# A differential-attention layer in float32: moving part of the softmax combination between ScalarE, VectorE and GpSimd, and one step later

## The chip, the cores and the metric

One core of a Trainium2 chip runs the whole kernel as one program. The metric is the device time of one execution in microseconds (us), here the median over runs. Beside it stands a profile of one execution, with the start and duration of each instruction on TensorE (PE), VectorE (DVE), ScalarE (ACT), GpSimd (POOL) and the queue of SyncE (SP).

## The reference

One transformer layer with 2048 sample tokens and 128 prompt tokens, model width 1024, all in float32. Four heads of differential attention stand beside a gated short convolution. The part that matters here, for the sample tokens (2048 queries, 2176 keys: 2048 of their own and 128 of a cache):

```python
def one(qblk):
    s = jnp.einsum('bqhmd,bkhmd->bhmqk', qblk, k).astype(jnp.float32) * scale
    p = jax.nn.softmax(s, axis=-1)
    a = p[:, :, 0] - lam * p[:, :, 1]
    return jnp.einsum('bhqk,bkhe->bqhe', a.astype(v.dtype), v)
```

Each head has two score maps m = 0, 1. Both get a softmax, the second is multiplied by -lam, and their sum `a` weighs the values. The projections ahead of it and the norm, gates and output matmul behind it don't change.

## The kernel before, in words

The kernel has three stages: projections (to about 885 us of the profile), attention, and output. The change is in attention.

**Tiles and steps.** 4 heads x 16 blocks of 128 queries are 64 tiles, numbered n (`NT` = 64). Tile n is scored in step n = 4·it + t. Each engine runs its own hand-ordered program; semaphores connect them. The first two or three rounds of four steps are written out, the rest are a hardware loop with a body of four steps, and a few drain steps follow.

**A step has four phases p = 0..3.** In phase p TensorE computes the scores of map m = p // 2 against the 1024 keys of half c = p % 2, into one of two pairs of PSUM banks (L839). VectorE takes the negated row maximum (L1494), ScalarE the exponential with that bias and a row sum (L1154), into `e0[t]` (map 0, four buffers) or `e1[b]` (map 1, two buffers, b = t % 2). TensorE may overwrite the pair when its exponential is done. The 128 cache keys of both maps go to PSUM bank 4 in phase 1, with a reduction (L1518) in phase 2 and two exponentials (L1143) in phase 3. Each row thus has three pieces (`PIECES`: columns 0 to 1024, 1024 to 2048, 2048 to 2176) for each map, each with its own maximum.

**Factors.** At the end of a step VectorE takes the minimum of the negated maxima of each map (L1514), and ScalarE computes the factor of each piece, exp(own maximum - common maximum), in two activations of three elements (L1169). In phase 0 of the next step VectorE multiplies factors and sums (L1502), adds them (L1506) and takes the reciprocal (L1510). GpSimd waits for that reciprocal, multiplies it by (1, -lam) (L644), and by the factors (L646): six coefficients per row, `stt[:, b, 7, :]`.

**Combination of a tile**, e0 = c0·e0 + c1·e1 piece by piece, in place in `e0[t]`. Columns 0 to 1024: ScalarE scales e1 (`scale_first`, L1128), then VectorE does the rest (`combine`, L1476), in phase 2 of the next step (`S_COMB` = 1), behind the reduction of the cache scores. Columns 1024 to 2176: GpSimd, with a scaling of e1 (L650) and one of e0 (L653) for each of the three parts of `PARTS`, and two adds (L659).

**Transposes and products.** `S_TR` = 2 steps after its scores a tile is transposed in 17 blocks of 128 keys (L820, five groups). ScalarE evacuates four groups (L1103), VectorE the group with g = 3 (`tr_dve`, L1469). Then two tiles at a time are multiplied by the values (L828): 9 key blocks in one step, 8 in the other, `S_PV` = 4 steps behind. `att_out` and `att_store` bring the result out. Each float32 matmul of a product is two instructions.

**What releases what.** `a_ready` (VectorE's part combined) and `a1_ready` (GpSimd's part) gate the transposes and the reuse of `e0` and `e1`. VectorE executes in order: within phase 0 the reduction, the copy of `tr_dve`, then L1502, L1506, L1510. SyncE loads keys, queries and values ahead; the values of the next head wait for the last product of the old one. In the drain VectorE also runs `prompt_maps` (the prompt's own softmax) and splits the output weights (`wo_lo`).

## Time and profile before

| | |
|---|---|
| median of 3 runs | 1815.59 us (1812.12 to 1816.68) |
| the profiled execution | 1812.12 us, its span 1810.3 us |
| mean granted TensorE clock | 0.973 of 2.4 GHz |
| TensorE busy | 1684.4 us (93%) |
| VectorE busy | 1044.8 us (58%) |
| ScalarE busy | 789.7 us (44%) |
| GpSimd busy | 753.8 us (42%) |

The busy shares are means over three stages with different limits; the attention stage runs from about 886 to 1570 us and has to be read by itself. A duration of an instruction holds what it waits for inside the engine; consecutive instructions of one engine can overlap by some hundredths of a us in the record, so distances from start to start are used where a chain is added up.

### The profile page before, as it was taken

To read this page: it belongs to the slowest core of one execution; us is meant where nothing else is said; L and a number is where in the kernel's file an instruction comes from. 1 tells how busy PE (TensorE), PEld (TensorE's weight loads), DVE (VectorE), ACT (ScalarE), POOL (GpSimd) and SP (SyncE) were. 2 spreads that over 40 slices of the span, in tenths; PEclk is the share of its full clock that TensorE was granted. 3 is DMA by queue.
4 is the path that set the end of the run, shared out by engine and by line. 5 is a ranking of instruction groups with operands and counts; after the bars stand their busy time and mean duration, and the time that the engine had idled before them with its cause. 6 is when DMAs were issued, how large, how long until landed. Compare 5 with 4: busy or idle time off the path is not lost.

```text
span 1810.3 us, 25375 instructions
## 1 busy us (share of the span) xinstructions
PE 1684.4 (93%) x8526; PEld 1465.4 (81%) x8526; DVE 1044.8 (58%) x1393; ACT 789.7 (44%) x1659; POOL 753.8 (42%) x807
## 2 busy tenths in 40 slices
PE   4899999989999999999589999999999999669999
PEld 1688888879989989999468888888888888558889
DVE  2552887862242322422577777777777777465653
ACT  4562333330010100100288888888888888321110
POOL 0001888860000000000188888888888888200000
PEclk7899999999999999999899999999999999779999
DMA  9962222331020120200541141114011110455441
...
DMA packets 131474, 163.69 MB, mean 90 GB/s; under 512 B 10464, under 2 KB 119776, under 8 KB 130272
## 3 DMA queue, kind: packets, MB, share of 16 engines
...
q8 instruction: 27, 0.44, 0.1%
...
## 4 chain that ended last, share of the span: by engine, by line
PE 76%; DVE 10%; DMA 4%; issue 4%; SPq 2%; ACT 2%; ACTq 1%; POOL 1%; DVEq 0%; POOLq 0%
PE ps L688 38%; PE ps L839 11%; PE ps L914 10%; PE ps L828 9%; PE ps L820 4%; DVE stt L1494 3%; DVE e L1476 2%; PE ps L752 1%; DMA wad<-in_w_ada 1%; PE ps L897 1%; DMA worw<-in_w_out 1%; DVE w L1260 1%; DMA raw<-in_w_in 1%; DVE stt L1518 1%; DMA spill_cv<-scr 1%
## 5 line engine op out<-in xcount | busy, mean ns | idle before, releaser
L688 PE MATMUL ps<-hT,w 128*128 128x448 f32 (+1 forms) x3360 | 688.1, 365 | 12.6 <-DVE w L1260 12.6
L688 PEld LDWEIGHTS ps<-hT,w 128*128 128x128 f32 x3360 | 623.1, 188 | 70.9 <-issue 27.1
L1494 DVE TENSOR_REDUCE stt<-ps 128x1 f32<-128x1024 f32 x256 | 312.6, 1221 | 133.8 <-PE ps L839 131.7
L839 PE MATMUL ps<-kb,qb 128*128 (+1 forms) x1280 | 331.9, 390 | 46.4 <-ACT e L1154 23.6
L1154 ACT ACTIVATE e<-ps,stt 128x1024 f32<-128x1024 f32 x256 | 285.5, 1115 | 139.5 <-DVE stt L1494 139.3
L839 PEld LDWEIGHTS ps<-kb,qb 128*128 128x128 f32 x1280 | 204.3, 191 | 85.5 <-issue 38.2
L828 PE MATMUL ps<-at,vb 128*128 128x256 f32 x1088 | 272.2, 380 | 0.0
L644 POOL TENSOR_TENSOR stt<-stt,lamc 128x2 f32<-128x2 f32 x64 | 12.5, 195 | 579.0 <-DVE stt L1510 579.0
L828 PEld LDWEIGHTS ps<-at,vb 128*128 128x128 f32 x1088 | 203.7, 190 | 35.9 <-issue 0.2
L650 POOL TENSOR_TENSOR e<-e,stt 128x512 f32<-128x512 f32 (+1 forms) x192 | 218.5, 1138 | 5.0
L914 PE MATMUL ps<-mix,wo 128*128 128x448 f32 (+1 forms) x960 | 204.1, 372 | 7.2 <-DVE mix L1564 7.2
L914 PEld LDWEIGHTS ps<-mix,wo 128*128 128x128 f32 x960 | 180.8, 191 | 27.3 <-DVE mix L1564 7.6
L659 POOL TENSOR_TENSOR e<-e 128x512 f32<-128x512 f32 (+1 forms) x128 | 179.1, 1418 | 0.0
L820 PE MATMUL ps<-cst,e 128*128 128x128 f32 x1088 | 168.1, 276 | 8.0 <-DVE at L1469 7.3
L1065 ACT ACTIVATE scr<-ps 128x448 f32<-128x448 f32 (+1 forms) x40 | 20.8, 532 | 346.4 <-PE ps L688 346.4
L820 PEld LDWEIGHTS ps<-cst,e 128*128 128x128 f32 x1088 | 137.4, 143 | 38.2 <-DVE at L1469 7.7
L653 POOL TENSOR_TENSOR e<-e,stt 128x512 f32<-128x512 f32 (+1 forms) x192 | 160.4, 835 | 0.0
L1331 DVE RECIPROCAL qx<-qx 128x448 f32<-128x448 f32 (+1 forms) x40 | 114.8, 2870 | 54.3 <-ACT qx L1030 54.2
L613 POOL TENSOR_TENSOR qx<-qx,scr 128x448 f32<-128x448 f32 (+1 forms) x40 | 45.7, 1143 | 202.6 <-DVE qx L1335 200.6
L1103 ACT ACTIVATE at<-ps 128x512 f32<-128x512 f32 (+1 forms) x256 | 124.2, 512 | 12.8 <-PE ps L820 12.7
L1476 DVE SCALAR_TENSOR_TENSOR e<-e,stt 128x1024 f32<-128x1024 f32 x64 | 111.9, 1748 | 6.0 <-ACT e L1128 6.0
L688 PE MATMUL ps<-w,hT 128*128 128x512 f32 x408 | 99.9, 404 | 14.0 <-DVE hT L1307 14.0
...
## 6 DMA issues: line engine op xcount, KB each, us to landing
...
```

Source lines behind the costliest of these rows:

```text
L650: pool.tensor_tensor(e1[:, b, k0:k1], e1[:, b, k0:k1], stt[:, b, 7, 3 + c:4 + c].to_broadcast([P, k1 - k0]), ALU.mult)\
L653: pool.tensor_tensor(e0[:, t, k0:k1], e0[:, t, k0:k1], stt[:, b, 7, c:c + 1].to_broadcast([P, k1 - k0]), ALU.mult)\
L659: add = pool.tensor_tensor(e0[:, t, k0:k1], e0[:, t, k0:k1], e1[:, b, k0:k1], ALU.add)
L688: mm = pe.matmul(out, slot_of(l, j), rhs_of(r, j), start=(i == 0 and j == 0), stop=(i == 2 and j == DJ - 1))
L820: mm = pe.transpose(trbank(g)[:, i * P:(i + 1) * P], e0[:, t, (j0 + i) * P:(j0 + i + 1) * P], ident)
L828: mm = pe.matmul(ps[:, 7, b * 2 * P:(b + 1) * 2 * P], vb[:, js[i]], at[:, b, 0, js[i], :], start=(half == 0 and i == 0), stop=(half == 1 a ...
L839: mm = pe.matmul(out[:, c0 - k0:c1 - k0], qb[:, t, ver, m], keys, start=(ver == 0), stop=(ver == 1))
L914: mm = pe.matmul(ps[:, k % 4, 0:n], wo[:, o, l, j], mix[:, tg % 2, r, j, 0:n], start=(half == 0 and i == 0 and j == H), stop=(half == 1 an ...
L1103: act.activation(at[:, t // 2, 0, j0:j0 + cnt, (t % 2) * P:(t % 2 + 1) * P], trbank(g).rearrange("p (j q) -> p j q", j=cnt), ACT.Copy).the ...
L1154: act.activation(dst[:, c * 1024:(c + 1) * 1024], ps[:, 2 * c:2 * c + 2, :].rearrange("p c n -> p (c n)"), ACT.Exp, bias=stt[:, b, 0, 3 * ...
L1476: dve.scalar_tensor_tensor(e0[:, t, k0:k1], e0[:, t, k0:k1], stt[:, t % 2, 7, 0:1], e1[:, t % 2, k0:k1], ALU.mult, ALU.add).then_inc(a_rea ...
L1494: dve.tensor_reduce(stt[:, b, 0, 3 * m + c:3 * m + c + 1], ps[:, 2 * c:2 * c + 2, :].rearrange("p c n -> p (c n)"), AX.X, ALU.max, negate= ...
```

## The change

The stages of the pipeline move by one step: the combination to 2 steps behind the scores, transposes to 3, products to 5, stores to 7, and with the odd distance the halves of the products change places between even and odd steps. ScalarE's scaling of e1 is taken out. GpSimd scales all of e1 (pieces 0, 2, 1 in that order), and of e0 only columns 1024 to 2048, where it also does the add. VectorE combines columns 0 to 1024 in phase 0, now ahead of L1502, the copy of `tr_dve` and the reciprocal, and the 128 cache columns in phase 2, ahead of the cache reduction. VectorE also computes the difference of common and own maxima in phase 3, so that ScalarE needs one exponential of six elements where it had two of three.

```diff
--- before.py
+++ after.py
@@ -59,9 +59,8 @@
 ITS = H * QT // 4
 TGROUPS = [(0, 4), (4, 4), (8, 4), (12, 4), (16, 1)]
 PIECES = [(0, 1024), (1024, SAMPLE), (SAMPLE, KEYS)]
-PARTS = [(1, 1024, 1536), (1, 1536, SAMPLE), (2, SAMPLE, KEYS)]
-
-S_COMB, S_TR, S_PV, S_OUT = 1, 2, 4, 6
+
+S_COMB, S_TR, S_PV, S_OUT = 2, 3, 5, 7
 GATES = [(0, 3), (3, 3), (6, 2)]
 G0 = T - 3 * P
 
@@ -521,11 +520,11 @@
                         load_wo(1)
                     if it % 4 == 0 and t == 0 and head + 1 < H:
                         load_k(head + 1)
-                    if it % 4 == 0 and head > 0 and t == 2:
+                    if it % 4 == 0 and head > 0 and t == 3:
                         sp.wait_ge(pv_mm, 4 * it - 1)
                         load_v(head, 0)
-                    if it % 4 == 0 and head > 0 and t == 3:
-                        sp.wait_ge(pv_mm, 4 * it)
+                    if it % 4 == 1 and head > 0 and t == 0:
+                        sp.wait_ge(pv_mm, 4 * (it - 1))
                         load_v(head, 1)
                     if it + 1 < ITS:
                         load_q(t, (it + 1) // 4, ((it + 1) % 4) * 4 * P + t * P)
@@ -646,18 +645,16 @@
                 pool.tensor_tensor(three(stt[:, b, 7, :]), three(stt[:, b, 3, :]), bc(stt[:, b, 6, 2:4]), ALU.mult)\
                     .then_inc(coef_done, 1)
                 pool.wait_ge(coef_done, n + 1)
-                for c, k0, k1 in PARTS:
+                for c in (0, 2, 1):
+                    k0, k1 = PIECES[c]
                     pool.tensor_tensor(e1[:, b, k0:k1], e1[:, b, k0:k1],
                                        stt[:, b, 7, 3 + c:4 + c].to_broadcast([P, k1 - k0]), ALU.mult)\
                         .then_inc(e1_done, 1)
-                    pool.tensor_tensor(e0[:, t, k0:k1], e0[:, t, k0:k1],
-                                       stt[:, b, 7, c:c + 1].to_broadcast([P, k1 - k0]), ALU.mult)\
-                        .then_inc(e0_done, 1)
-                for i, (k0, k1) in enumerate(((1024, 1536), (1536, KEYS))):
-                    pool.wait_ge(e1_done, 3 * n + 1 + 2 * i)
-                    pool.wait_ge(e0_done, 3 * n + 1 + 2 * i)
-                    add = pool.tensor_tensor(e0[:, t, k0:k1], e0[:, t, k0:k1], e1[:, b, k0:k1], ALU.add)
-                add.then_inc(a1_ready, 1)
+                pool.tensor_tensor(e0[:, t, k0:k1], e0[:, t, k0:k1], stt[:, b, 7, 1:2].to_broadcast([P, k1 - k0]), ALU.mult)\
+                    .then_inc(e0_done, 1)
+                pool.wait_ge(e1_done, 3 * (n + 1))
+                pool.wait_ge(e0_done, n + 1)
+                pool.tensor_tensor(e0[:, t, k0:k1], e0[:, t, k0:k1], e1[:, b, k0:k1], ALU.add).then_inc(a1_ready, 1)
 
             for t in range(4):
                 factors(t, t)
@@ -808,8 +805,7 @@
 
                 j0, cnt = TGROUPS[g]
                 if g == 0:
-                    pe.wait_ge(a_ready, n + 1)
-                if g == 2:
+                    pe.wait_ge(a_ready, 2 * (n + 1))
                     pe.wait_ge(a1_ready, n + 1)
 
                 if g == 1:
@@ -855,16 +851,16 @@
                             pe.wait_ge(expc_done, n)
                         transposes(n - 1 - S_TR, (t - 1 - S_TR) % 4, 4)
                     if pv:
-                        half = t % 2
-                        b = t // 2
+                        half = 1 - t % 2
+                        b = 0 if t in (1, 2) else 1
                         if p == 1 - half:
-                            pe.wait_ge(s_v[half], (32 if half else 16) * ((it + 3) // 4))
+                            pe.wait_ge(s_v[half], (32 if half else 16) * ((it + (2 if t == 0 else 3)) // 4))
                             if half == 0:
-                                pe.wait_ge(t_act, 4 * (n - 3) + 3)
-                                wait(pe, att_evac, 2 * it - (2 if t == 0 else 1))
+                                pe.wait_ge(t_act, 4 * (n - 4) + 3)
+                                wait(pe, att_evac, 2 * it - (2 if t == 1 else 1))
                             else:
-                                pe.wait_ge(t_act, 4 * (n - 3))
-                                pe.wait_ge(t_dve, n - 3)
+                                pe.wait_ge(t_act, 4 * (n - 4))
+                                pe.wait_ge(t_dve, n - 4)
                         product(b, half, p)
                     if tr:
                         transposes(n - S_TR, (t - S_TR) % 4, p)
@@ -1122,13 +1118,7 @@
...
-            def scale_first(n, t):
-
-                act.wait_ge(coef_done, n + 1)
-                act.activation(e1[:, t % 2, 0:1024], e1[:, t % 2, 0:1024], ACT.Copy,
-                               scale=stt[:, t % 2, 7, 3:4]).then_inc(e1a_done, 1)
-
-            def step(it, t, sc=True, tr=True, tr_last=True, out=True, scale=True):
+            def step(it, t, sc=True, tr=True, tr_last=True, out=True):
                 n = 4 * it + t
                 b = t % 2
                 for p in range(4):
@@ -1137,7 +1127,7 @@
                         att_out(it, t)
                     if sc and p == 3:
                         act.wait_ge(mxc_done, n + 1)
-                        wait(act, a1_ready, n - 1)
+                        wait(act, a_ready, 2 * (n - 1))
                         for mc in range(2):
                             dst = e0[:, t] if mc == 0 else e1[:, b]
                             em = act.activation(dst[:, SAMPLE:KEYS], ps[:, 4, mc * P:(mc + 1) * P], ACT.Exp,
@@ -1149,7 +1139,9 @@
                         if p == 0:
                             wait(act, t_mm, 5 * (n - 3))
                         if p == 2:
-                            wait(act, a_ready, n - 1)
+                            wait(act, a_ready, 2 * (n - 1) - 1)
+                        if p == 3:
+                            wait(act, a1_ready, n - 1)
                         dst = e0[:, t] if m == 0 else e1[:, b]
                         act.activation(dst[:, c * 1024:(c + 1) * 1024],
                                        ps[:, 2 * c:2 * c + 2, :].rearrange("p c n -> p (c n)"), ACT.Exp,
@@ -1159,33 +1151,28 @@
                         tr_act(n - 1 - S_TR, (t - 1 - S_TR) % 4, 4)
                     if out and p == 0:
                         att_store(it, t)
-                    if scale and p == 1:
-                        scale_first(n - 1, (t - 1) % 4)
                     if tr and p < 3:
                         tr_act(n - S_TR, (t - S_TR) % 4, p)
                 if sc:
-                    act.wait_ge(gm_done, n + 1)
-                    for m in range(2):
-                        fm = act.activation(stt[:, b, 3, 3 * m:3 * m + 3], stt[:, b, 0, 3 * m:3 * m + 3], ACT.Exp,
-                                            scale=-1.0, bias=stt[:, b, 5, 2 + m:3 + m])
-                    fm.then_inc(f_done, 1)
+                    act.wait_ge(d_done, n + 1)
+                    act.activation(stt[:, b, 3, :], stt[:, b, 2, :], ACT.Exp).then_inc(f_done, 1)
 
...
@@ -1469,11 +1456,11 @@
                 dve.tensor_copy(at[:, t // 2, 0, j0:j0 + cnt, (t % 2) * P:(t % 2 + 1) * P],
                                 trbank(3).rearrange("p (j q) -> p j q", j=cnt)).then_inc(t_dve, 1)
 
-            def combine(n, t):
-
-                k0, k1 = PIECES[0]
-                dve.wait_ge(e1a_done, n + 1)
-                dve.scalar_tensor_tensor(e0[:, t, k0:k1], e0[:, t, k0:k1], stt[:, t % 2, 7, 0:1],
+            def combine(n, t, c):
+
+                k0, k1 = PIECES[c]
+                dve.wait_ge(e1_done, 3 * n + (1 if c == 0 else 2))
+                dve.scalar_tensor_tensor(e0[:, t, k0:k1], e0[:, t, k0:k1], stt[:, t % 2, 7, c:c + 1],
                                          e1[:, t % 2, k0:k1], ALU.mult, ALU.add).then_inc(a_ready, 1)
 
             def bc(x):
@@ -1495,12 +1482,14 @@
                                           ps[:, 2 * c:2 * c + 2, :].rearrange("p c n -> p (c n)"), AX.X, ALU.max,
                                           negate=True).then_inc(mx_done, 1)
 
-                    if p == 0 and tr_last:
-                        tr_dve(n - 1 - S_TR, (t - 1 - S_TR) % 4)
+                    if p == 0 and comb:
+                        combine(n - S_COMB, (t - S_COMB) % 4, 0)
                     if p == 0 and den:
                         dve.wait_ge(f_done, n)
                         dve.tensor_tensor(stt[:, 1 - b, 4, :], stt[:, 1 - b, 3, :], stt[:, 1 - b, 1, :], ALU.mult)\
                             .then_inc(fz_done, 1)
+                    if p == 0 and tr_last:
+                        tr_dve(n - 1 - S_TR, (t - 1 - S_TR) % 4)
                     if p == 0 and den:
                         dve.wait_ge(fz_done, n)
                         dve.tensor_reduce(stt[:, 1 - b, 5, 0:2], three(stt[:, 1 - b, 4, :]), AX.X, ALU.add)\
@@ -1513,12 +1502,15 @@
                         dve.wait_ge(mx_done, 4 * n + 4)
                         dve.tensor_reduce(stt[:, b, 5, 2:4], stt[:, b, 0, :].rearrange("p (m c) -> p m c", m=2), AX.X,
                                           ALU.min).then_inc(gm_done, 1)
+                        dve.wait_ge(gm_done, n + 1)
+                        dve.tensor_tensor(three(stt[:, b, 2, :]), bc(stt[:, b, 5, 2:4]), three(stt[:, b, 0, :]),
+                                          ALU.subtract).then_inc(d_done, 1)
+                    if p == 2 and comb:
+                        combine(n - S_COMB, (t - S_COMB) % 4, 2)
                     if sc and p == 2:
                         dve.wait_ge(s_ctx, n + 1)
                         dve.tensor_reduce(stt[:, b, 0, 2:6:3], ps[:, 4, 0:2 * P].rearrange("p (m k) -> p m k", m=2), AX.X,
                                           ALU.max, negate=True).then_inc(mxc_done, 1)
-                    if p == 2 and comb:
-                        combine(n - S_COMB, (t - S_COMB) % 4)
 
             for it in range(2):
                 for t in range(4):
```

## Rows read from the trace of the kernel before

**Rows 1.** Page: span; busy us, share and instructions by engine.

```profile
span 1810.3 us, 25375 instructions
...
PE 1684.4 (93%) x8526; PEld 1465.4 (81%) x8526; DVE 1044.8 (58%) x1393; ACT 789.7 (44%) x1659; POOL 753.8 (42%) x807
```

**Rows 2.** Stretches: us, busy us (count) per engine, granted clock, DMA.

```profile
905.00:923.00 18.00, 12.68 (x65) 8.94 (x65) 15.01 (x21) 16.16 (x38) 16.69 (x20) 1.00 0.86 183
923.85:1541.40 617.55, 596.61 (x3240) 502.69 (x3241) 477.98 (x661) 514.05 (x1169) 533.17 (x601) 1.00 0.17 46
```

**Rows 3.** Waits, 923 to 1541 us: us in total, times, longest.

```profile
POOL stt L644 <- DVE stt L1510: 75.0, 60, 3.1
...
PE ps L839 <- ACT e L1154: 15.6, 29, 0.6
```

**Rows 4.** Timeline, GpSimd: first and last of 61 multiplies L644, tiles 3 and 63.

```profile
928.33 0.20 POOL L644 TENSOR_TENSOR stt<-stt,lamc 128x2 f32<-128x2 f32 x1 [3.14 <-DVE stt L1510]
...
1542.72 0.20 POOL L644 TENSOR_TENSOR stt<-stt,lamc 128x2 f32<-128x2 f32 x1 [0.50 <-DVE stt L1510]
```

**Rows 5.** Chain of waits: start, us, TensorE pieces at their floor.

```profile
1104.00 1.38 PE ps L839 x8
...
1116.20 0.44 PE ps L820 x4
1116.63 0.93 PE ps L839 x4
1117.56 1.73 PE ps L828 x8
```

**Rows 6.** Timeline, GpSimd, one tile: start, us, engine, line, operation.

```profile
1123.06 0.20 POOL L644 TENSOR_TENSOR stt<-stt,lamc 128x2 f32<-128x2 f32 x1 [1.72 <-DVE stt L1510]
1123.33 0.20 POOL L646 TENSOR_TENSOR stt<-stt 128x6 f32<-128x6 f32 x1
1123.61 1.04 POOL L650 TENSOR_TENSOR e<-e,stt 128x512 f32<-128x512 f32 x1
...
1127.60 1.38 POOL L650 TENSOR_TENSOR e<-e,stt 128x128 f32<-128x128 f32 x1
1128.95 0.39 POOL L653 TENSOR_TENSOR e<-e,stt 128x128 f32<-128x128 f32 x1
1129.31 2.78 POOL L659 TENSOR_TENSOR e<-e 128x512 f32<-128x512 f32 x2
```

**Rows 7.** Timelines of VectorE, ScalarE and TensorE beside that tile.

```profile
1121.83 0.68 DVE L1469 COPY at<-ps 128x512 f32<-128x512 f32 x1
1122.42 0.16 DVE L1502 TENSOR_TENSOR stt<-stt 128x6 f32<-128x6 f32 x1
...
1122.81 0.17 DVE L1510 RECIPROCAL stt<-stt 128x2 f32<-128x2 f32 x1
...
1127.17 1.55 DVE L1476 SCALAR_TENSOR_TENSOR e<-e,stt 128x1024 f32<-128x1024 f32 x1
1128.65 1.21 DVE L1494 TENSOR_REDUCE stt<-ps 128x1 f32<-128x1024 f32 x1
...
1129.89 1.11 ACT L1154 ACTIVATE e<-ps,stt 128x1024 f32<-128x1024 f32 x1 [0.55 <-DVE stt L1494]
...
1131.24 1.18 PE L839 MATMUL ps<-kb,qb 128*128 x4 [0.57 <-ACT e L1154]
```

**Rows 8.** GpSimd, 128-column scalings by form; timelines in the fill.

```profile
L650 POOL TENSOR_TENSOR e<-e,stt 128x128 f32<-128x128 f32 x60 | 82.9, 1381 | 0.0
...
914.64 1.07 DVE L1502 TENSOR_TENSOR stt<-stt 128x6 f32<-128x6 f32 x1
...
912.90 2.78 POOL L659 TENSOR_TENSOR e<-e 128x512 f32<-128x512 f32 x2
```

**Rows 9.** Timeline, VectorE: first reduction of step 4, and the copy behind prompt_maps.

```profile
925.96 1.23 DVE L1494 TENSOR_REDUCE stt<-ps 128x1 f32<-128x1024 f32 x1 [3.71 <-PE ps L839]
...
1561.32 0.68 DVE L1469 COPY at<-ps 128x512 f32<-128x512 f32 x1
```

24 lines of the change are left out of this document (12 added, 12 removed).

## The prediction

> **What bounds the kernel now.** I read the busy shares of the page first [rows 1]: TensorE is busy 93% of the span, GpSimd 42%. The share of GpSimd misleads, since all its softmax work lies in one stage. The stretch view of that stage [rows 2] is 617.55 us for the steps of tiles 4 to 63 (64 tiles of 128 queries in all): TensorE 596.6 busy, GpSimd 533.2, at full granted clock (2.4 GHz). It was also full in the fill, 905 to 923, where TensorE was busy only 12.68 of 18 us, so I let the clock stand for a TensorE that idles more. Two engines are close to full, and the edit moves work onto the second. The waits [rows 3] say how close: GpSimd idles 75.0 us in 60 steps, 1.25 us each, always for the reciprocal L1510; TensorE waits 15.6 us for exponentials.
>
> GpSimd begins each tile with the multiply by lamc (L644). From tile 3, where the pipeline has filled, to tile 63 these are 60 intervals [rows 4]: (1542.72 - 928.33)/60 = 10.24 us per tile.
>
> TensorE's floor, from pieces of the chain of waits [rows 5]: 512-column scores 0.93 us per 4, transposes 0.44 per 4, product matmuls 1.73 per 8, the context scores 1.38 - 0.93 = 0.45. Per tile 4 x 0.93 + 0.45 + 17 x 0.11 + 17 x 0.216 = 9.71 us. So no more than 0.5 us per tile, some 30 us in all, can be won.
>
> GpSimd's chain for one tile [rows 6]: factors 1123.06 to 1123.61 = 0.55; four 512-wide scalings 3.99, or 1.00 each; the 128-wide one 1.35, where its twin takes 0.36; the two adds 2.78 for 1152 elements, 2.41 ns per element. In all about 9.0 of 10.24.
>
> **A lock between VectorE and GpSimd.** The 1.35 against 0.36 is the row that decides this case [rows 6]. Both read 128 columns of the same tiles. The slow one is issued while VectorE's combine L1476 runs, and both end together, at 1128.7 [rows 7]; so GpSimd stood still 0.99 us. It works the other way too: the combine took 1.55 here, issued at 1127.17 while a GpSimd scaling was in flight to 1127.60; from there on it needed 1.05 until the next reduction was issued at 1128.65. And even a 6-element multiply L1502, normally 0.16, took 1.07 when a GpSimd add was running [rows 8]. It ended at 915.71, when GpSimd's pair of adds did (912.90 + 2.78 = 915.68). Reductions from PSUM lie beside GpSimd work undisturbed. So VectorE instructions with two SBUF operands and GpSimd's instructions exclude each other, whole instruction by whole instruction. The Trainium skill (SBUF — State Buffer, Who interferes with whom) says of such a pair that whoever comes first holds the shared ports for its whole instruction; rows 7 and 8 agree, with 0.4 and 0.9 us of waiting, and what follows is built on these rows.
>
> **The change, part by part.**
>
> *ScalarE* loses scale_first (1024 columns) and one of two tiny exponentials. It had room; this is on no path that binds. Worth nothing by itself.
>
> *GpSimd.* Before: e1 and e0 scalings of 1152 columns each and an add of 1152. After: e1 scalings of 1024, 128, 1024, one e0 scaling of 1024, one add of 1024. A scaling costs (1.00 - 0.36)/384 = 1.66 ns per element, so 1024 columns 1.00 + 512 x 1.66 ns = 1.85. The add costs 1024 x 2.41 = 2.47; it now waits for the scaling just before it, 0.07 (a 0.20 factor multiply is followed after 0.27 to 0.28 [rows 6]). Sum 0.55 + 3 x 1.85 + 0.36 + 0.07 + 2.47 = 9.0, without any lock. It was 8.0 without its lock. Bounds for a 1024-wide scaling: 1.66 ns x 1024 = 1.70 from below, twice the 512-wide reported duration 1.04 = 2.1 from above. I take 1.85, from the two widths that the rows show. By the Trainium skill (GPSIMD Engine Reference, Performance versus the Vector engine) a two-input elementwise instruction takes about 2.6 cycles at 1.2 GHz, 2.17 ns per element. An estimate by that page would put the scalings at 2.22 each and the add at 2.22, 0.9 us more per tile and some 50 us more in all; the rows on the scalings contradict it (1.00 for 512), so it has no part in the sum.
>
> *VectorE.* The 1024-wide combine moves from phase 2 of the next step to phase 0 of the step after that, ahead of L1502 to L1510, whose reciprocal starts GpSimd on the next tile. A 128-wide combine comes in phase 2, and in phase 3 the difference tile (two small SBUF operands, so a party to the lock). Queued behind the combine on VectorE are the small chain, the copy L1469, and the next reduction from PSUM, on which ScalarE's exponential and TensorE's scores wait.
>
> The question is where GpSimd stands when the moved combine is issued. Let t = 0 be the release of the ports to it.
> - Combine, ports free: 1128.65 - 1127.60 = 1.05. Then copy, L1502, L1506, L1510: 1121.83 to 1122.98 = 1.15, and 0.08 to GpSimd's start [rows 6, 7]. GpSimd starts the next tile at 2.3.
> - GpSimd: factors to 2.85, e1 to 4.7, the 128-wide combine 0.1, e1 to 5.15, e1 to 7.0, e0 to 8.85, the add from about 9.0.
> - VectorE meanwhile: second reduction from 2.2 to 3.4, its exponential and the start of TensorE's fourth scores behind it (1129.89 to 1131.24, 1.35 [rows 7]) at 4.8. The scores take 0.93, their reduction ends at 7.0, the minimum at 7.2. Now the difference wants the ports and e0's scaling holds them to 8.85. So VectorE is free again at 9.0, reduces the next tile's first pair (1.15 in order), and issues the next combine at 10.15.
> - The add runs from about 9.0 to 11.5. The combine falls into its middle, and waits 1.3 us. GpSimd then has nothing left until that combine and the reciprocal are through.
>
> So the loop closes: the add, the combine, the small chain, and GpSimd's whole tile are one serial ring. Its length: 0.08 + 0.55 + 1.85 + 0.1 + 0.36 + 1.85 + 1.85 + 0.1 (stall by the difference) + 0.07 + 2.47 + 1.05 + 1.15 = 11.48 us per tile, against 10.24. The two stalls of 0.1 stand between 0 and the 0.99 of rows 6; they are for 128 and 6 elements instead of 1024, so near the lower end. The ring's lower bound is 11.48 - 0.2 - 3 x 0.15 = 10.8 (no small stalls, scalings at 1.70), the upper one 11.48 + 3 x 0.25 = 12.2 (scalings at 2.1); 11.2 to 12.1 is what I hold likely. Without the difference's wait the next scores would decide: TensorE starts them 2.2 or 3.1 us after the fourth (transposes 0.44, products 0.87 or 1.73, the scores themselves 0.93), so they end at 7.95 or 8.8, and the combine is issued 1.15 later, at 9.1 or 10.0, still inside the add, so the state holds itself.
>
> *Ends.* The first four steps gain nothing: VectorE waits 3.71 us at step 4 [rows 9] for TensorE, which waits there for its queries. From there the first combine adds 1.3 us. At the end one more step drains. GpSimd's last tile and prompt_maps decide: the copy L1469 at 1561.32 stands behind prompt_maps [rows 9], and the last combine now comes after these, 1.3 to 1.5 us, and then the transposes of the last tile, all five groups instead of the rest of them (3 us more); TensorE is earlier relative to the last reciprocal by 4 us since it idles in each step. I take +2, between -2 and +6. The output weights and all after it follow as before. SyncE's v loads move by a step with the products, at no cost: GpSimd's ring gives the loads more time, not less.
>
> Sum: 60 x (11.48 - 10.24) = 74.4; + 1.3 + 2 = **+78 us**. Against the profiled execution's own 1812.1 that is 1890; against the median 1815.6 of the runs it is 1893. I say 1892.
>
> **Rivals.**
> *A. The ring does not close, GpSimd runs without pause.* If the combine came before the add, in the e0 scaling, GpSimd would be held 1.0 and go on, with 9.0 + 1.0 + 0.2 = 10.2 per tile, as now: 1810 to 1820. It starts so in the fill, where GpSimd lags. Against it: L1502 follows the combine at once and is itself a two-operand instruction. It then waits for the add, 2.5 us, and the reciprocal with it, which ends GpSimd's lag. It decides if VectorE's next small instruction wins the ports from a GpSimd instruction that was already waiting.
> *B. Every other step escapes.* Step work alternates, 17 products being 9 and 8. If a short step brings the combine before the add (it must come 1.2 us earlier than I have it), one in two rings is cut: some 10.9 per tile, 1812 + 2 + 60 x 0.66 = 1854.
> *C. It gets faster.* The old combine stands in phase 2 in front of the fourth reduction, and TensorE's only idle (0.57 at a time) is behind it. With it gone a step could come down to TensorE's 9.71 and the 0.2 of loop turns, 9.95: 60 x -0.29 = -17, 1797. It needs GpSimd under 9.9, so no port stall from the large combine; that holds only if the 0.99 of rows 6 is something else than the lock. It stands in all steps: the slow scaling's mean over 60 is 1.381 [rows 8].
> *D. Several waits add up*: the 128-wide combine falls at the start of a 1.85 scaling and pushes the fourth reduction: over 12.3 per tile, above 1935.
>
> **How the numbers follow.** The ring 0.68, its own range 1812 + 3 + 60 x 0.96 = 1873 (11.2) to 1812 + 3 + 60 x 1.86 = 1927 (12.1); B 0.12; A 0.09; C 0.05; D 0.06. The range takes in B, and the ring's lower bound of 10.8 (1849), and leaves out A, C and D: 1848 to 1926. Faster than before by over 0.3% (5 us, about what a measurement of this kernel can tell from nothing) is C and a little of A, 0.06; within 0.3% most of A, 0.06; slower 0.88.
>
> **What the profile after would show.** Right: intervals of the lamc multiply at 11.3 to 11.8, alike from step to step; GpSimd idle 2.2 us per tile before it; the 1024-wide combine lasting 2 to 3 us; the difference lasting 1 to 2; TensorE's busy share in the stage 84%; the L1502 multiply short. Wrong: intervals at 10.2 with no idle on GpSimd (A), combines under 1.4 us (C), intervals alternating by over 1 us (B). My weakest step is the place of the combine in the add, which rests on a schedule laid out by hand from durations.

## The result: 1.045 times the time before

| | before | after |
|---|---|---|
| median of 4 runs each | 1816.03 us (1812.12 to 1816.68) | 1892.98 us (1891.60 to 1901.45) |
| ratio, 95% interval | | 1.0449 [1.0424, 1.0474] |
| the profiled execution, its span | 1812.12, 1810.3 us | 1895.10, 1893.3 us |
| 60 intervals of the lamc multiply, mean | 10.24 us [rows 4] | 11.51 us |

The kernel got slower by 77 us. The profiled executions stand 83.0 us apart, since the one of after is 2 us above its median and the one of before 4 below. All sums below are made against these 83.0.

The page of the changed kernel, its span and its first busy line, to be laid beside [rows 1]. Line numbers are now those of the changed kernel: L643 is the multiply by lamc, L650 the scalings of e1, L653 that of e0, L657 the add, L1463 the combine, L1489 the six-element multiply, L1456 the copy, L1499 the reciprocal, L1506 the difference, L1481 the reduction of scores; L835, L816 and L824 are TensorE's scores, transposes and products.

```profile
span 1893.3 us, 25309 instructions
PE 1703.5 (90%) x8526; PEld 1461.0 (77%) x8526; DVE 1166.0 (62%) x1521; ACT 721.4 (38%) x1531; POOL 749.7 (40%) x615
```

GpSimd is not busier (749.7 us against 753.8) although it scales 896 columns more per tile, 1.5 us: a port stall of 1 us, 128 columns of the add (0.3) and three instructions fewer stand against it. VectorE is busier by 121 us. Most of that is time inside instructions that wait. The stretch view, first the steps of the attention stage, then three short pieces that are read further down (columns as in [rows 2]):

```profile
933.00:1620.00 687.00, 612.41 (x3215) 496.24 (x3214) 588.27 (x774) 447.18 (x1045) 524.99 (x418) 0.99 0.15 41
...
1194.00:1196.50 2.50, 0.88 (x4) 0.38 (x3) 2.50 (x4) 1.63 (x4) 0.76 (x1) 1.00 0.15 52
1196.50:1201.50 5.00, 4.93 (x19) 4.14 (x20) 3.58 (x6) 2.53 (x4) 4.49 (x6) 0.66 0.00 0
1221.00:1226.00 5.00, 5.00 (x29) 4.39 (x30) 4.27 (x5) 3.29 (x6) 4.56 (x6) 1.00 0.00 0
```

TensorE is busy 612.41/687 = 89% of the stage, where it was 597/618 = 97% [rows 2]. The waits, over 923 to 1600 us, beside [rows 3]:

```profile
ACT e L1146 <- DVE stt L1481: 210.8, 230, 2.5
POOL stt L643 <- DVE stt L1499: 143.7, 59, 4.4
PE ps L816 <- DVE at L1456: 53.7, 44, 1.7
```

Two lines carry the result. GpSimd's wait for the reciprocal grew from 75.0 to 143.7 us, 1.25 to 2.4 us per tile. And there is a wait that [rows 3] has not: TensorE stands before its first transposes, 44 times, for VectorE's copy, 53.7 us.

Now the timeline, first of one tile and then, after the break, the lines in the next that the second route ends with:

```profile
1227.99 2.37 POOL L657 TENSOR_TENSOR e<-e 128x1024 f32<-128x1024 f32 x1
1230.39 1.28 DVE L1463 SCALAR_TENSOR_TENSOR e<-e,stt 128x1024 f32<-128x1024 f32 x1
1231.66 0.69 DVE L1456 COPY at<-ps 128x512 f32<-128x512 f32 x1
1232.69 0.20 POOL L643 TENSOR_TENSOR stt<-stt,lamc 128x2 f32<-128x2 f32 x1 [2.33 <-DVE stt L1499]
1233.25 4.11 POOL L650 TENSOR_TENSOR e<-e,stt 128x1024 f32<-128x1024 f32 x3
1235.61 1.90 DVE L1463 SCALAR_TENSOR_TENSOR e<-e,stt 128x128 f32<-128x128 f32 x1
1237.32 1.94 POOL L653 TENSOR_TENSOR e<-e,stt 128x1024 f32<-128x1024 f32 x1
1239.28 0.17 DVE L1506 TENSOR_TENSOR stt<-stt 128x6 f32<-128x6 f32 x1
1239.40 2.38 POOL L657 TENSOR_TENSOR e<-e 128x1024 f32<-128x1024 f32 x1
1240.59 2.27 DVE L1463 SCALAR_TENSOR_TENSOR e<-e,stt 128x1024 f32<-128x1024 f32 x1
1242.86 0.68 DVE L1456 COPY at<-ps 128x512 f32<-128x512 f32 x1
1243.60 0.66 PE L816 MATMUL ps<-cst,e 128*128 128x128 f32 x4 [1.70 <-DVE at L1456]
1243.89 0.20 POOL L643 TENSOR_TENSOR stt<-stt,lamc 128x2 f32<-128x2 f32 x1 [2.10 <-DVE stt L1499]
...
1250.60 2.37 POOL L657 TENSOR_TENSOR e<-e 128x1024 f32<-128x1024 f32 x1
1252.06 1.23 DVE L1481 TENSOR_REDUCE stt<-ps 128x1 f32<-128x1024 f32 x1 [1.43 <-PE ps L835]
1253.20 1.27 DVE L1463 SCALAR_TENSOR_TENSOR e<-e,stt 128x1024 f32<-128x1024 f32 x1
1254.47 0.68 DVE L1456 COPY at<-ps 128x512 f32<-128x512 f32 x1
```

*First route, the forecast ring.* GpSimd's tile runs without a gap from 1232.69 to 1241.78, 9.09 us. The combine issued at 1240.59 falls into the add and ends at 1242.86, 1.08 us after it: 1.2 us of its 2.27 are waiting. Then come the multiply, the copy, the sum and the reciprocal, and GpSimd starts again 2.10 us after its add. 9.09 + 2.10 = 11.19 us.

*Second route, not forecast.* TensorE's first transposes need the bank that the copy empties. The copy ends at 1243.54, the transposes start at 1243.60, and TensorE, in its order, is then at work without a wait until the scores are there whose reduction starts at 1252.06, 8.5 us later. Reduction, combine and the next copy follow, which ends at 1255.15: 11.61 us from copy to copy. In that step the combine (1253.20) comes 0.2 us after the add's end (1250.60 + 2.37) and does not wait at all; in the step shown first it is 0.03 us. So VectorE is here behind TensorE, not behind GpSimd, and GpSimd's idle time is longer again (2.33 in the step shown first).

The two routes take turns. The reason lies in TensorE's order: the product matmuls are spread unevenly. The stretch view of the two intervals that begin with the multiplies at 1232.69 and 1243.89, for the product line L824 alone, has 10 of them in the first and 24 in the second:

```profile
1232.69:1243.89 11.20, 2.65 (x10) 1.89 (x10) 1.00 0.12 35
1243.89:1255.50 11.61, 5.83 (x24) 4.46 (x24) 1.00 0.08 23
```

By the pieces of [rows 5] that is some 8.2 and 11.2 us of work for TensorE, an estimate, since the intervals are cut at GpSimd's starts and not at TensorE's. In the light interval it has time to wait 1.7 us for the copy; in the heavy one it has none, and the next copy comes late.

The 60 intervals repeat, four at a time, as 11.40, 11.19, 11.61, 11.19, apart from six of them that are 13.0 to 13.5. By these numbers the 83.0 us come from:

| | us |
|---|---|
| ring's own length, 60 x (11.19 - 10.24) | 57 |
| second route longer than the ring, 15 x 0.21 + 15 x 0.42 | 9.5 |
| six long intervals, where the clock was lower | 10.0 |
| start of tile 3: 930.94 against 928.33 | 2.6 |
| after tile 63's multiply: 83.0 - (1621.50 - 1542.72) | 4.2 |

The rows add up to 83.3; the last interval is 11.18 where the second row takes 11.61.

*The long intervals.* The granted clock over each of the six is 0.87, and 1.00 over all the others. The stretches above show one of them. TensorE waited 1.69 us for the copy, and after it the granted clock is 0.66 over 5 us, so about two thirds of these at the lower level, 1.2 GHz, though TensorE was busy 4.93 of the 5. After an equal wait at 1220.99 it stays at 1.00, 2.4 GHz. The same eight scores matmuls after the one and the other, in the timeline of TensorE:

```profile
1196.57 0.66 PE L816 MATMUL ps<-cst,e 128*128 128x128 f32 x4 [1.69 <-DVE at L1456]
1196.98 2.31 PE L835 MATMUL ps<-kb,qb 128*128 x8
...
1220.99 0.66 PE L816 MATMUL ps<-cst,e 128*128 128x128 f32 x4 [1.70 <-DVE at L1456]
1221.41 1.61 PE L835 MATMUL ps<-kb,qb 128*128 x8
```

The small instructions by shape, mean ns of one behind the comma:

```profile
L1463 DVE SCALAR_TENSOR_TENSOR e<-e,stt 128x128 f32<-128x128 f32 x60 | 109.8, 1830 | 0.0
L1463 DVE SCALAR_TENSOR_TENSOR e<-e,stt 128x1024 f32<-128x1024 f32 x60 | 108.5, 1809 | 0.0
L1506 DVE TENSOR_TENSOR stt<-stt 128x6 f32<-128x6 f32 x60 | 15.4, 256 | 2.1
```

The 128-wide combine takes as long as the 1024-wide one. It is issued at 1235.61 within GpSimd's third e1 scaling and has to let all of it pass. Alone it takes 0.3 us (0.33 at the last tile). The Trainium skill (SBUF — State Buffer, Who interferes with whom) states of a VectorE instruction with two inputs in SBUF that the engine which issues first has the shared ports for its whole instruction, and that the order decides and not the shape of the operation; this row agrees, with 1.5 us of waiting for 128 columns.

### The profile page after: what moved, and what is told of

Read it like the earlier page. It is cut to its first block, busy times and chain, and to the rows that moved or that the text cites. A ratio compares the mean times of both kernels' runs of the same rounds, so it can differ in the third digit from the quotient of the medians.

```text
span 1893.3 us, 25309 instructions
## 1 busy us (share of the span) xinstructions
PE 1703.5 (90%) x8526; PEld 1461.0 (77%) x8526; DVE 1166.0 (62%) x1521; ACT 721.4 (38%) x1531; POOL 749.7 (40%) x615
## 4 chain that ended last, share of the span: by engine, by line
PE 69%; DVE 17%; issue 5%; DMA 4%; SPq 3%; ACT 1%; POOL 1%; DVEq 0%; ACTq 0%; POOLq 0%
PE ps L685 37%; PE ps L910 10%; PE ps L835 8%; DVE e L1463 8%; PE ps L824 8%; PE ps L816 4%; DVE stt L1481 2%; DVE at L1456 1%; PE ps L749 1%; DMA scr<-in_xT 1%; PE ps L893 1%; DMA worw<-in_w_out 1%; DMA spill_cv<-scr 1%; DMA qb<-spill_q 1%; DVE stt L1512 1%
## 5 line engine op out<-in xcount | busy, mean ns | idle before, releaser
L835 PE MATMUL ps<-kb,qb 128*128 (+1 forms) x1280 | 336.9, 394 | 49.5 <-ACT e L1146 30.9
L1481 DVE TENSOR_REDUCE stt<-ps 128x1 f32<-128x1024 f32 x256 | 312.3, 1221 | 95.0 <-PE ps L835 94.6
L824 PE MATMUL ps<-at,vb 128*128 128x256 f32 x1088 | 279.4, 388 | 9.2 <-ACT atto L1107 9.2
L835 PEld LDWEIGHTS ps<-kb,qb 128*128 128x128 f32 x1280 | 206.5, 193 | 86.0 <-ACT e L1146 39.5
L643 POOL TENSOR_TENSOR stt<-stt,lamc 128x2 f32<-128x2 f32 x64 | 12.6, 197 | 653.9 <-DVE stt L1499 653.9
L650 POOL TENSOR_TENSOR e<-e,stt 128x1024 f32<-128x1024 f32 (+1 forms) x192 | 262.9, 1398 | 5.0
L824 PEld LDWEIGHTS ps<-at,vb 128*128 128x128 f32 x1088 | 209.4, 196 | 47.9 <-issue 9.7
L816 PE MATMUL ps<-cst,e 128*128 128x128 f32 x1088 | 175.1, 279 | 59.9 <-DVE at L1456 59.3
L1463 DVE SCALAR_TENSOR_TENSOR e<-e,stt 128x1024 f32<-128x1024 f32 (+1 forms) x128 | 227.6, 1778 | 0.0
L816 PEld LDWEIGHTS ps<-cst,e 128*128 128x128 f32 x1088 | 130.2, 141 | 114.2 <-DVE at L1456 83.8
L657 POOL TENSOR_TENSOR e<-e 128x1024 f32<-128x1024 f32 x64 | 152.6, 2384 | 9.2
L653 POOL TENSOR_TENSOR e<-e,stt 128x1024 f32<-128x1024 f32 x64 | 125.1, 1954 | 0.0
```

The source lines that it names most:

```text
L650: pool.tensor_tensor(e1[:, b, k0:k1], e1[:, b, k0:k1], stt[:, b, 7, 3 + c:4 + c].to_broadcast([P, k1 - k0]), ALU.mult)\
L653: pool.tensor_tensor(e0[:, t, k0:k1], e0[:, t, k0:k1], stt[:, b, 7, 1:2].to_broadcast([P, k1 - k0]), ALU.mult)\
L657: pool.tensor_tensor(e0[:, t, k0:k1], e0[:, t, k0:k1], e1[:, b, k0:k1], ALU.add).then_inc(a1_ready, 1)
L816: mm = pe.transpose(trbank(g)[:, i * P:(i + 1) * P], e0[:, t, (j0 + i) * P:(j0 + i + 1) * P], ident)
L824: mm = pe.matmul(ps[:, 7, b * 2 * P:(b + 1) * 2 * P], vb[:, js[i]], at[:, b, 0, js[i], :], start=(half == 0 and i == 0), stop=(half == 1 a ...
L835: mm = pe.matmul(out[:, c0 - k0:c1 - k0], qb[:, t, ver, m], keys, start=(ver == 0), stop=(ver == 1))
```

## The experiments

Two theories stood at the start. **The ring**: add, combine, small chain and GpSimd's tile in series set the step. **Rival, load**: GpSimd is simply the fuller engine with its longer instructions, and its 2.1 us of idle time are slack that anything may use. Later a **second route** through the copy and TensorE, and a **third** through whatever small VectorE instruction waits for the ports, had to be told apart from the ring. Edits are against the changed kernel unless said otherwise. "Interval" is the mean over the 60 of the lamc multiply in the profiled execution, and each ratio is to the kernel before, measured again beside that run. Line numbers in the rows of a run are those of its own kernel.

### Order on VectorE

**copy_first**: the copy before the combine.

```
-   combine(n - S_COMB, (t - S_COMB) % 4, 0)
    tr_dve(n - 1 - S_TR, (t - 1 - S_TR) % 4)
+   combine(n - S_COMB, (t - S_COMB) % 4, 0)
    six-element multiply, sum, reciprocal
```

> The changed kernel, in phase 0 only the copy of the transposes moved ahead of the combine; the reciprocal stays behind it. Two rings: the ring through TensorE is cut, the one through GpSimd is shorter by the copy's 0.6: 10.6 us per tile where it was 11.2 to 11.6, some 1835 to 1860 us. Rival copy alone: all of the loss comes back, 1810 to 1825. Rival load alone: no change, 1885 to 1900. The steps of 13.2 us with a slower granted clock should be gone, as TensorE's wait of 1.7 us for the copy is.

Measured: 1845.64 us, 1.0164 [1.0142, 1.0186], interval 10.71, alike from step to step. In the timeline:

```profile
1303.38 1.91 DVE L1463 SCALAR_TENSOR_TENSOR e<-e,stt 128x1024 f32<-128x1024 f32 x1
...
1312.54 2.38 POOL L657 TENSOR_TENSOR e<-e 128x1024 f32<-128x1024 f32 x1
1316.54 0.20 POOL L643 TENSOR_TENSOR stt<-stt,lamc 128x2 f32<-128x2 f32 x1 [1.63 <-DVE stt L1499]
```

The copy (0.6 us) left the ring: idle 1.63, and 9.09 + 1.63 = 10.72 is the interval. TensorE's wait for the copy is 14.7 us, 0.5 at most, where it was 53.7 and up to 1.7, and there is no long interval. One exchange of two lines gives 47 of the 77 us back, although the combine still waits for the add (1.91 for 1.05). The ring is 0.48 shorter and not 0.60: the sum waits for the multiply's result, which the copy used to cover, and from the start of the multiply to that of the sum it is still 0.19 us, where it was 0.67 with the copy between them. It agrees with the table above: ring 60 x (11.19 - 10.71) = 29, second route 9.5, clock 10, in sum 48.

**recip_first**: multiply, sum and reciprocal before the combine, the copy last.

```
+   six-element multiply, sum, reciprocal
    combine(n - S_COMB, (t - S_COMB) % 4, 0)
    tr_dve(n - 1 - S_TR, (t - 1 - S_TR) % 4)
-   six-element multiply, sum, reciprocal
```

> The changed kernel, in VectorE's phase 0 only the order altered: reduction, L1489 multiply, sum, reciprocal, then the 1024-wide combine, then the copy of the transposes. Two rings (mine): the ring through GpSimd (its tile 9.1 us, then combine and reciprocal 2.1) is cut, the ring through TensorE (copy, transposes of group 1, scores, reduction, combine, copy: 11.4 us in every other step) stays. GpSimd's idle of 2.1 us falls under 1; some 10.5 to 11.0 us per tile, 1840 to 1870 us. Rival copy alone (the whole loss is TensorE waiting for the late copy): no change, 1885 to 1900. Rival load alone (GpSimd's longer work, whatever the order): no change, 1885 to 1900.

Measured: 1921.45 us, 1.0572 [1.0553, 1.0590], interval 11.91. Missed, in direction too. The idle time of GpSimd did fall to 0.49 us, and every other interval is 10.60, so the ring was cut. But the copy now stands behind sum and reciprocal as well, so the second route is longer, near 12.0, and TensorE waits 2.0 us at a time. The clock falls more often: 24 of 60 intervals are 13.4 or more, with a granted clock of 0.87 or 0.88 over each. The waits shown are one of an interval of 12.05, after which the clock stays at 1.00, and one of an interval of 13.47. In the timeline and in the stretch view:

```profile
1300.93 0.66 PE L816 MATMUL ps<-cst,e 128*128 128x128 f32 x4 [2.00 <-DVE at L1456]
1323.59 0.66 PE L816 MATMUL ps<-cst,e 128*128 128x128 f32 x4 [2.02 <-DVE at L1456]
1324.01 2.28 PE L835 MATMUL ps<-kb,qb 128*128 x8
```

```profile
1300.00:1305.00 5.00, 4.07 (x25) 3.63 (x26) 4.00 (x6) 2.42 (x5) 4.84 (x6) 1.00 0.00 1
1325.00:1330.00 5.00, 5.00 (x20) 4.05 (x19) 3.46 (x3) 3.14 (x7) 4.86 (x5) 0.69 0.00 0
```

**all_first**: multiply, copy, sum and reciprocal before the combine.

```
+   six-element multiply; tr_dve(...); sum, reciprocal
    combine(n - S_COMB, (t - S_COMB) % 4, 0)
-   tr_dve(...); six-element multiply, sum, reciprocal
```

> The changed kernel, in phase 0 everything (multiply, copy, sum, reciprocal) ahead of the 1024-wide combine. Two rings: both are cut. What is left is GpSimd's serial work with one port stall of about 1.0, 10.1 to 10.4 us per tile, 1805 to 1835 us, GpSimd almost never idle. Rival copy alone: 1810 to 1825 too, but then recip_first does not gain. Rival load alone: 1885 to 1900.

Measured: 1874.33 us, 1.0312 [1.0289, 1.0334], interval 11.15: 11.04 to 11.13, apart from two of 12.3. Missed: I had taken both routes out and the ring stayed.

```profile
1320.85 2.36 POOL L657 TENSOR_TENSOR e<-e 128x1024 f32<-128x1024 f32 x1
1321.79 1.45 DVE L1487 TENSOR_TENSOR stt<-stt 128x6 f32<-128x6 f32 x1
1324.04 1.28 DVE L1463 SCALAR_TENSOR_TENSOR e<-e,stt 128x1024 f32<-128x1024 f32 x1
1324.18 1.20 POOL L643 TENSOR_TENSOR stt<-stt,lamc 128x2 f32<-128x2 f32 x1 [0.97 <-DVE stt L1497]
```

The multiply of six elements is issued at 1321.79, within the add, and lasts until the add's end at 1323.21. It takes the combine's place in the ring, and the copy behind it is late as before. Then the combine, issued 0.14 before GpSimd's two-element multiply, holds that one for 1.0 us. 9.09 + 1.0 + 0.97 = 11.1. It is the reason that rival A had against itself: what is put in front of the combine is a party to the lock too.

This run also bears on the clock. TensorE waits 1.7 us for the copy in every other interval, 30 times, as in the changed kernel, and the clock fell in only two of them:

```profile
1300.51 0.66 PE L816 MATMUL ps<-cst,e 128*128 128x128 f32 x4 [1.76 <-DVE at L1456]
...
1302.00:1307.00 5.00, 5.00 (x19) 4.04 (x18) 2.82 (x4) 3.38 (x7) 4.84 (x6) 0.66 0.00 0
```

So a wait of this length doesn't decide it alone.

### Load on GpSimd

**pool_plus**: one more scaling of 512 columns per tile, on a buffer that nothing reads.

```
+   pool.tensor_tensor(vpad[:, 0:4] (512 columns), vpad[:, 4:8],
+                      stt[:, b, 7, 3:4].to_broadcast([P, 512]), ALU.mult)
    for c in (0, 2, 1):
```

> The changed kernel plus one GpSimd scaling of 512 columns on an unused buffer in each tile, 1.0 us, right behind the factors. Two rings: GpSimd's idle of 2.1 us before each tile is no slack, since it is part of the ring. Each interval grows from 11.35 to about 12.2 and the idle stays at 2.1: 1893 + 50 to 60 = 1940 to 1955 us. If the idle were slack (rival copy alone): it falls to 1.1 us and the time stays, 1890 to 1900. Rival load alone: 60 x 1.0, as mine, but with the idle unexplained.

Measured: 1976.49 us, 1.0888 [1.0868, 1.0908], interval 12.76. Slack would have taken the instruction for nothing. GpSimd's idle time before L644 stayed (121.9 us in 53 waits, 2.3 each; it was 2.4), so no part of it was free. The first two intervals, each with the ring's own 2.10 us of idle, are 12.18, that is 11.19 + 0.99: the 1.00 us of a 512-column scaling, in full. Then TensorE's waits for the copy reach 3.4 us, the granted clock of the stage is 0.90, and 11.8 goes in turn with 13.4 and 14.1, 28 of them, so the ring is seen by itself in these two alone. Per interval it is 12.76 - 11.51 = 1.25 us more, 75 us in 60. The intervals under 12.9 have a mean of 11.86 against 11.32, which is 32 of these, and the long ones bring the other 43.

**act_scale**: ScalarE scales the first 1024 columns of e1 again, as before the change.

```
-   for c in (0, 2, 1):
+   for c in (2, 1):
+   act.activation(e1[:, t % 2, 0:1024], e1[:, t % 2, 0:1024], ACT.Copy, scale=stt[:, t % 2, 7, 3:4])
```

> The changed kernel, but the scaling of e1's first 1024 columns is back on ScalarE (phase 1 of the next step), so GpSimd's chain is 9.1 - 1.85 = 7.2 us; order and depth as changed. Two rings: the ring through GpSimd is 9.3 and binds no more, the one through TensorE (copy behind the combine) stays at about 11.4 in every other step, the others go to 9.5 to 10.0. Mean 10.6, some 1830 to 1860 us. Rival load alone (GpSimd's longer work is the whole cost): all comes back or more, 1795 to 1815. Rival GpSimd's ring alone: the same.

Measured: 1868.57 us, 1.0306 [1.0277, 1.0336], interval 11.00: 10.56, 11.41 and 11.6. GpSimd has 1.85 us less, so a ring of 9.3 is what the first theory gives; the long steps stand at 11.41 to 11.6 all the same. That is the second route, now bare. The short steps, 10.56 instead of the expected 9.5 to 10, put the total above what was expected by 9 us; in them the difference waits for the end of the add, 0.61 to 0.63 us for 0.17.

**act_copy_first**: act_scale and copy_first together. Both routes out.

> As act_scale, and in phase 0 the copy moved ahead of the 1024-wide combine. Two rings: neither binds, TensorE's own work of 9.7 to 9.8 us per tile does, with small stalls: 9.9 to 10.1 per tile, 1792 to 1806 us, faster than the kernel before. If some third wait through VectorE takes over (the small multiply L1489 waiting for a GpSimd add), 10.2 to 10.7 and 1812 to 1845.

Measured: 1850.79 us, 1.0196 [1.0175, 1.0217], interval 10.74. Missed. GpSimd idles 3.6 us per tile (210.3 in 59 waits), TensorE hardly waits for the copy, and still the step is not shorter than with copy_first alone. In the timeline the difference, which cost nothing in the changed kernel, now falls into GpSimd's work:

```profile
1303.60 2.09 DVE L1515 TENSOR_TENSOR stt<-stt 128x6 f32<-128x6 f32 x1
1305.62 1.21 DVE L1490 TENSOR_REDUCE stt<-ps 128x1 f32<-128x1024 f32 x1
```

**act_copy_two_exps**: the same, and the difference tile undone: two tiny exponentials on ScalarE again, no subtraction on VectorE.

```
-   dve.tensor_tensor(three(stt[:, b, 2, :]), bc(stt[:, b, 5, 2:4]), three(stt[:, b, 0, :]), ALU.subtract)
-   act.activation(stt[:, b, 3, :], stt[:, b, 2, :], ACT.Exp)
+   for m in range(2):
+       act.activation(stt[:, b, 3, 3*m:3*m+3], stt[:, b, 0, 3*m:3*m+3], ACT.Exp, scale=-1.0, bias=...)
```

> act_copy_first, and the difference tile is undone too (two exponentials of three elements on ScalarE as before, no difference on VectorE). In act_copy_first the difference waits 1.5 to 1.9 us for the ports in front of the next reduction, with 10.7 us per tile. Third route through VectorE (mine now): 9.9 to 10.2 per tile, 1795 to 1815 us. Rival (the rest of the loss is the 128-wide combine, or ScalarE's scaling): no change, 1845 to 1855 us.

Measured: 1825.25 us, 1.0051 [1.0037, 1.0066], interval 10.32: 9.79 in turn with 10.9. The 26 us against act_copy_first are the third route; it lay in the short intervals, 10.72 before and 9.79 now. Neither length is to be held against the floor of 9.71 from [rows 5], which is a mean: the intervals of 10.9 have 24 product matmuls and those of 9.79 have 10, so TensorE's own work is some 11.2 and 8.2 us. It is 19.4 in two steps, which take 20.7, and the kernel before, whose intervals alternate too (10.8 and 9.5 to 9.9), takes 20.5.

**two_exps**: the difference undone in the changed kernel, alone.

> The changed kernel with only the difference tile undone. By its profile the difference mostly takes 0.17 us, its mean is 0.26, so it holds nothing up there: 1883 to 1900 us, no change. By the prediction's schedule, in which it waited 1.65 us but inside the ring's slack, also no change. Rival (it is what delays VectorE, in the changed kernel too): 1850 to 1875 us.

Measured: 1896.98 us, 1.0461 [1.0438, 1.0484], interval 11.50. No change, as expected. The same six elements are worth 0 here and 26 us there: a stall costs by what is queued behind it, and in the changed kernel the difference mostly takes 0.17 us and lies ahead of nothing that is late. Seven intervals are long here, 13.1 us at a granted clock of 0.87.

**pool_halves**: the 1024-wide GpSimd instructions as two of 512 each, so that whoever waits has less to wait for.

```
-   pool.tensor_tensor(e0[:, t, k0:k1], e0[:, t, k0:k1], e1[:, b, k0:k1], ALU.add)
+   for h0 in range(k0, k1, 512):
+       pool.tensor_tensor(e0[:, t, h0:h0 + 512], e0[:, t, h0:h0 + 512], e1[:, b, h0:h0 + 512], ALU.add)
```

> The changed kernel, each 1024-wide GpSimd instruction cut into two of 512, the same elements. Port stalls of single instructions shrink: the 128-wide combine waits under 1.0 where it waited 1.75. Two rings: the combine now goes in after the first half of the add, but the small multiply behind it waits for the second half, and GpSimd is held 1.05 by the combine; ring 11.2 to 11.5, 1880 to 1905 us, no real change. Rival (the loss is the length of GpSimd's instructions): 10.3 to 10.8 per tile, 1825 to 1860 us.

Measured: 1947.31 us, 1.0730 [1.0702, 1.0758], interval 12.35. Missed in direction: slower than the changed kernel by 54 us. GpSimd's wait for the reciprocal is 2.2 us each (118.9 in 54), TensorE's waits for the copy are 2.8 us, and the stage's granted clock is 0.93 with 22 long intervals. The intervals under 12.9 have a mean of 11.64 against 11.32, 19 us in 60. How much of these is the fixed part of more instructions and how much VectorE getting its turn inside GpSimd's tile was not separated; the rest, some 31 us, are the long intervals.

### The parts of the change alone

**split_only**: the kernel before with only the new division of work: three e1 scalings, one e0 scaling and one add on GpSimd, two combines on VectorE, both in the old place.

```
-   combine(n - S_COMB, (t - S_COMB) % 4)            (phase 2, as before)
+   combine(n - S_COMB, (t - S_COMB) % 4, 0)
+   combine(n - S_COMB, (t - S_COMB) % 4, 2)
```

> The kernel before with only the new division of work: GpSimd scales e1 whole and e0 columns 1024 to 2048 and adds 1024; VectorE combines pieces 0 and 2; ScalarE scales nothing. Depths, and the place of the combine in phase 2 of the next step, as before. Two rings and the lock: GpSimd 9.1 + 1.05 (held by the combine) = 10.15 without a pause, and the small multiply L1502 that starts it waits for GpSimd's add, so 0.5 more: 10.6 to 10.8 per tile, 1835 to 1850 us. Rival place alone (only the combine's place in phase 0 costs): 10.2 to 10.3, 1808 to 1822 us. Rival load alone: 11.3, 1885 to 1900 us.

Measured: 1930.98 us, 1.0623 [1.0593, 1.0654], interval 12.03. Missed by 80 us. The intervals are 11.44 and 11.86, apart from 13 of 13.7 to 13.8 in which the granted clock is 0.84 to 0.95. Without these 13 the mean is 11.55, so some 29 of the 116 us go with the clock; the other 87 come with the division of work.

```profile
1304.34 4.11 POOL L651 TENSOR_TENSOR e<-e,stt 128x1024 f32<-128x1024 f32 x3
1307.54 3.89 DVE L1473 SCALAR_TENSOR_TENSOR e<-e,stt 128x1024 f32<-128x1024 f32 x2
1308.40 2.88 POOL L654 TENSOR_TENSOR e<-e,stt 128x1024 f32<-128x1024 f32 x1
1311.35 1.21 DVE L1491 TENSOR_REDUCE stt<-ps 128x1 f32<-128x1024 f32 x1
```

The two combines take 3.89 us for 1.4 us of own work; the first waits for the third e1 scaling, holds the e0 scaling in its turn (2.88 us for 1.85), and the second waits for that one. The fourth reduction, right behind, comes late, and TensorE waits 1.72 us for its exponential.

**deep_only**: the change without the new division of work: the deeper pipeline, and the one combine in phase 0 of the step after next.

```
-S_COMB, S_TR, S_PV, S_OUT = 1, 2, 4, 6              (the kernel before)
+S_COMB, S_TR, S_PV, S_OUT = 2, 3, 5, 7
+   combine(n - S_COMB, (t - S_COMB) % 4)            (phase 0, ahead of the multiply)
```

> Only the depths and the place of the change: stages one step later, the 1024-wide combine in phase 0 ahead of the small chain and the copy. Division of work as in the kernel before: GpSimd with instructions of 512 columns and fewer, scaling of e1 on ScalarE, no 128-wide combine, no difference. The wait of TensorE for the copy stays: 11.4 and 10.5 us by turns, 1850 to 1875 us, near act_scale's 1869. Rival division alone (place and depth cost nothing): 9.9 to 10.3, 1795 to 1820 us.

Measured: 1851.44 us, 1.0202 [1.0185, 1.0220], interval 10.79: 10.16, then 11.41 and 11.49. The long steps are the second route again, at the same length with GpSimd's old instructions.

So either half of the change costs by itself, 116 us (29 of them with the clock) and 36 us; together they cost 77. My reading of why they don't add is that the new place spares the fourth reduction what the new division does to it; no run took that apart.

**deep_copy_first**: deep_only with the copy ahead of the combine.

> deep_only with the copy ahead of the combine. Mine: all three routes are gone, TensorE's own 9.7 to 9.8 us and small stalls are left: 9.9 to 10.2 per tile, 1795 to 1812 us. Rival: a combine in phase 0 costs in any order, since the reduction of phase 1 stands behind it: 10.4 and more, over 1825 us.

Measured: 1828.27 us, 1.0071 [1.0055, 1.0087], interval 10.33: 9.79 in turn with 10.9. The second route is gone, 23 us, but the expected gain over the kernel before is not there. Two intervals in the stretch view, for the product line L828 alone, and three lines of the second of them:

```profile
1290.69:1301.65 10.96, 5.83 (x24) 4.46 (x24) 1.00 0.08 24
1301.65:1311.43 9.78, 2.64 (x10) 1.88 (x10) 1.00 0.13 40
...
1303.01 1.23 DVE L1496 TENSOR_REDUCE stt<-ps 128x1 f32<-128x1024 f32 x1 [0.28 <-PE ps L839]
1303.86 1.14 ACT L1128 ACTIVATE e<-e,stt 128x1024 f32<-128x1024 f32 x1
1305.38 1.11 ACT L1156 ACTIVATE e<-ps,stt 128x1024 f32<-128x1024 f32 x1
```

The long interval, with 24 product matmuls, is TensorE's own work, some 11.2 us by the same estimate as above. What can still be won is in the short one, 9.78 us for 8.2 of work. There the reduction is done at 1304.2 and its exponential starts 1.1 us later: ScalarE is at the scaling L1128 of 1024 columns and a copy of 512, which the late combine has pushed there. In the kernel before, with the combine in phase 2, the exponential behind that scaling starts 0.03 and 0.21 us after its reduction in the tile of [rows 6] and the next. That ScalarE's order is the whole of the 1.6 us is my reading of this timeline; no run took it out.

No version beat the kernel before. The nearest is act_copy_two_exps with 1.0051.

## Why the prediction was right, and where it was not

It said 1892 us, and the median is 1893. The mechanism was there, and four of its steps hold by their own numbers.
- *The ring exists and carries most of it*, 57 of 83 us. copy_first shortens it by 0.48 us, the 0.60 of the copy less what the copy had covered; pool_plus shows that GpSimd's pause is not slack.
- *The lock*: a combine of 1024, one of 128 and a multiply of 6 elements each waited to the end of the GpSimd instruction that was running (1.2, 1.5 and 1.3 us over their own). Reductions of 1024 columns from PSUM, at 1.20 to 1.23 us in all of these traces, never did.
- *GpSimd's durations*: three scalings in 4.07 us for 1.85 + 0.36 + 1.85, the add 2.38 where 2.47 was taken. The scaling was priced from two widths and not from the instruction count.
- *The pause*: 2.10 us where the ring binds, forecast at 2.2; behind the second route it is 2.33 and 2.54, and the mean is 2.4. L1489, the small multiply, takes 0.16 us, as forecast.

The agreement to 1 us is luck. The ring was 17 us too large, and what was missing came to 23: the second route 9.5, the clock 10, and 3.5 at the ends. The profiled executions stand 83 us apart and not the forecast 78, and only since the medians stand 77 apart does the forecast meet them.
- *The ring was 11.19, not 11.48.* GpSimd's tile was 9.09 us and not 9.20: the two stalls of 0.1 were not there, the add was 0.09 less, and the starts of its instructions lay 0.18 further apart than summed. From the add's end to the next tile it was 2.10 and not 2.28. Most of the 0.18 lies between the e0 scaling and the add, 2.08 us from start to start where 1.85 + 0.07 was summed. It is 0.29 x 60 = 17 us too much.
- *TensorE behind the copy was left out*, 9.5 us. The prediction moved the copy behind the waiting combine and listed it among what is queued there, but it named as waiting only the scores and ScalarE. The transposes, which fill the bank again that the copy empties, were not followed. act_scale and deep_only show this route by itself at 11.4 to 11.6. "Alike from step to step" was wrong with it: 11.40, 11.19, 11.61, 11.19. The prediction gave TensorE the same 9.71 us in every step and named the unevenness of the products only as 9 and 8; between GpSimd's starts it is 24 and 10 matmuls.
- *"I let the clock stand" was wrong*, 10 us. It rested on the fill, where TensorE idled more and the granted clock stayed at 2.4 GHz. In the stage six of 30 waits of 1.7 us were followed by pieces at 1.2 GHz. What sets these six apart is open: all_first has 30 such waits and two falls.
- *The small stalls changed places.* The 128-wide combine was to wait 0.1 and waits 1.5; the difference was to wait 1.65 and waits 0.1 on average. The order laid out by hand was some tenths of a us off, enough to swap the two. Neither delays the ring. Behind the 128-wide combine TensorE waits 0.57 us for one exponential, but in the light intervals alone, where it waits 1.7 us for the copy anyway.
- *TensorE's share* is 89%, not 84%. The 84% was the floor of 9.71 us over the step. But the busy time of before was already 9.89 per step, 10.24 x 596.6/617.55 [rows 2], and after it is 612.4/687 x 11.51 = 10.26; the matmuls at the lower clock account for up to 0.17 of this (the 10 us over 60), and 0.2 stays unexplained.
- *The ends*: +2.6 and +4.2 us, not +1.3 and +2. The end is within the -2 to +6 that it was given; the start is twice its term. The last combine (1.28 us) stands behind the whole work on the prompt maps, as was said, and TensorE waits 3.92 us for the copy after it.

Of the rivals, A is answered by all_first: the small multiply does wait for the add when it comes first. B, the combine ahead of the add every other step, did not come; steps do alternate, but since VectorE is late for another reason. C, faster, needed a GpSimd tile under 9.9 us without a port stall, and where all three routes were out of the way (act_copy_two_exps, deep_copy_first) the mean was 10.32, not 9.95 and no better than the 10.24 of before. Of D, half came: the 128-wide combine does fall at the start of a 1.85 scaling (1235.61), but what it pushes has slack. split_only is what D described in full, with intervals of 11.44 and 11.86 and, at a lower clock, 13.8.
